# Experts in blocks of 128 rows with accumulation in the output, and modulation pieces in three buffers, in a hybrid decoder layer on eight cores

### What is the reference?

```python
cond = jax.nn.silu(c)
mod = cond @ w_ada[l] + b_ada[l]          # (2048) @ (2048, 12288): 24 pieces of 512 columns
sh_a, sc_a, gt_a, sh_m, sc_m, gt_m = [m[:, None, :] for m in jnp.split(mod, 6, axis=-1)]
h = rmsnorm(x, norm_mix_g[l]) * (1.0 + sc_a) + sh_a
x = x + gt_a * hybrid_mixer(h, ...)
h = rmsnorm(x, norm_ffn_g[l]) * (1.0 + sc_m) + sh_m
x = x + gt_m * hier_moe(h, ...)
...
# hier_moe: best of 4 groups, best 2 of its 8 experts, per token
g_sel = jnp.argmax(g_logits, axis=-1)
e_in = jnp.take_along_axis(e_logits, g_sel[:, None, None], axis=1)[:, 0]
top_p, top_i = lax.top_k(jax.nn.softmax(e_in, axis=-1), TOP_K)
hg = jnp.einsum('td,edf->tef', t, w_gate_e[sl])   # D 2048, F 512
hu = jnp.einsum('td,edf->tef', t, w_up_e[sl])
act = jax.nn.silu(hg) * hu * comb[:, sl, None]
out = out + jnp.einsum('tef,efd->td', act, w_down_e[sl])
```

### Which lines change?

The modulation pieces from 8 on alternate between three buffers, two of which lie where attention and mLSTM outputs will be; the context's gate, key and first head weights are issued before the norm's work is over. The query work of a head is cut into more turns. The expert stage takes 47 steps of 128 rows: 32 experts and 15 extra steps. Gate and up now have the token rows as the stationary operand, so their product is transposed on TensorE before down; down lags one step. The middle x goes to D_out, and each step's rows are added to D_out by an accumulating indirect DMA, one after the other. The final sum is gone.

```diff
 H = 8
 EPS = 1e-6
 N_EXP = 32
-CAP = 256
-N_UNIT = 7
-NBLK = 2 * N_EXP + 2 * N_UNIT
+CAP = 128
+N_UNIT = 15
+NBLK = N_EXP + N_UNIT
 NOWHERE = 4095
 DFF = 512
...
-        badab_l = A.get(512, F32, parts=1)
+        wada_l = [x.rearrange("p h t -> p (h t)").rearrange("p (k n) -> p k n", n=512) for x in (oaT, hmT)] + [A.get(KC * 512, BF16, shape=[KC, 512])]
+        rowb_l = [A.get(512, F32, parts=1) for _ in range(3)]
+        badab_l = [A.get(512, F32, parts=1) for _ in range(3)]
 
         cosC = A.get(T, BF16, parts=64)
         sinC = A.get(T, BF16, parts=64)
 
         def later_pool(g, n):
-            if n > 8:
-                g.wait_ge(*W("pe_adl", "mm", n - 1))
-            g.dma_start(out=wada_l.rearrange("p (a k) n -> p a (k n)", a=4), in_=w_ada[n].rearrange("p (a n) -> p a n", a=4)).then_inc(*J("wadl", n))
-            later_gate_pool(g, n - 1)
-            g.dma_start(out=badab_l, in_=b_ada[0:1, n * 512:(n + 1) * 512]).then_inc(*J("badl", n))
+            m = n % 3
+            if n >= 11:
+                later_gate_pool(g, n - 3)
+            if n == 10:
+                g.wait_ge(*W("pe_ada", "col", 7))
+            g.dma_start(out=wada_l[m].rearrange("p (a k) n -> p a (k n)", a=4), in_=w_ada[n].rearrange("p (a n) -> p a n", a=4)).then_inc(*J("wadl%d" % m, n))
+            g.dma_start(out=badab_l[m], in_=b_ada[0:1, n * 512:(n + 1) * 512]).then_inc(*J("badl%d" % m, n))
 
         def later_gate_pool(g, n):
 
-            if n >= 8:
-                g.wait_ge(*W("v_adl", "row", n))
+            g.wait_ge(*W("v_adl", "row", n))
             if 8 <= n < 12 or 20 <= n < 24:
                 gg = n - 8 if n < 12 else n - 16
-                g.dma_start(out=gt_d[0:1, gg * 512:(gg + 1) * 512], in_=rowb_l).then_inc(*J("gt", n))
+                g.dma_start(out=gt_d[0:1, gg * 512:(gg + 1) * 512], in_=rowb_l[n % 3]).then_inc(*J("gt%d" % (n % 3), n))
 
         def later_end_pool(g):
-            later_gate_pool(g, 23)
+            for n in (21, 22, 23):
...
+        GATES = ("gt0", 21), ("gt1", 22), ("gt2", 23)
 
         def later_pe(pe, n):
             later_mm_pe(pe, n)
@@ -324,9 +328,9 @@
...
         def later_mm_pe(pe, n):
             b = take(pe)
-            pe.wait_ge(*W("wadl", n))
+            pe.wait_ge(*W("wadl%d" % (n % 3), n))
             for kc in range(KC):
-                i = pe.matmul(bank(b, parts=1), cond[:, kc:kc + 1], wada_l[:, kc, :], start=(kc == 0), stop=(kc == KC - 1))
...
@@ -336,19 +340,19 @@
                 b = take(pe)
                 pe.wait_ge(*W("v_adl", "row", n))
                 for j in range(4):
-                    i = pe.matmul(bank(b)[:, j:j + 1], rowb_l[0:1, j * 128:(j + 1) * 128], ones_f[0:1, 0:1])
...
 
         def later_row_dve(v, n):
             v.wait_ge(*W("pe_adl", "mm", n))
-            v.wait_ge(*W("badl", n))
-            if 12 <= n - 1 < 20:
-                v.wait_ge(*W("pe_adl", "col", n - 1))
-            elif n > 8:
-                v.wait_ge(*W("gt", n - 1))
-            v.tensor_tensor(rowb_l, bank(pe_bank["adl", n], parts=1), badab_l, ALU.add).then_inc(*I("v_adl", "row", n))
+            v.wait_ge(*W("badl%d" % (n % 3), n))
+            if 12 <= n - 3 < 20:
+                v.wait_ge(*W("pe_adl", "col", n - 3))
+            elif n >= 11:
+                v.wait_ge(*W("gt%d" % (n % 3), n - 3))
+            v.tensor_tensor(rowb_l[n % 3], bank(pe_bank["adl", n], parts=1), badab_l[n % 3], ALU.add).then_inc(*I("v_adl", "row", n))
...
+        CTX_PIECES, OWN_PIECES = {1: 8, 2: 9, 3: 10, 5: 11, 6: 12}, {1: 21, 3: 22, 5: 23}
+
         def ctx_pool(g):
-            for n in range(8, 13):
+            later_pool(g, 8)
+            later_pool(g, 9)
+            later_pool(g, 10)
+            after(g, ("v_rope", "end"), ("a_rope", "end"))
+            gate_pool(g, "gc", tab_c)
+            kv_pool(g, "kc", kv_c)
+            later_pool(g, 11)
+            ctx_head_w_pool(g, 0)
+            for n in range(12, 15):
                 later_pool(g, n)
-            after(g, ("a_nc", "xs", 7), ("pe_nc", "tr", 7, 1))
-            gate_pool(g, "gc", tab_c)
-            after(g, ("v_gc", "gates"))
-            ctx_head_w_pool(g, 0)
-            kv_pool(g, "kc", kv_c)
+            after(g, ("a_nc", "xs", 7), ("pe_nc", "tr", 7, 1), ("v_gc", "gates"))
             for hh in range(H):
                 if hh + 1 < H:
                     ctx_head_w_pool(g, hh + 1)
                 if hh == 0:
                     after(g, ("v_kc", "pss", 1), ("pe_kc", "pss", 1))
                 ctx_head_halo_pool(g, hh)
...
         def own_pool(g):
             after(g, ("v_mc", "st", 7, 7), ("a_mc", "sb", 7), ("pe_mc", "u", 7, 7))
+            later_pool(g, 23)
+            gate_pool(g, "go", tab_o)
             kv_pool(g, "ko", kv_o)
             g.dma_start(out=wcq, in_=kview(w_in, C_CQ, C_CQ + 512)).then_inc(*J("wcq", "all"))
-            for n in range(21, 24):
-                later_pool(g, n)
-            after(g, ("a_no", "xs", 7), ("pe_no", "tr", 7, 1), ("v_no", "hT", 7, 1))
-            gate_pool(g, "go", tab_o)
             later_end_pool(g)
-            after(g, ("pe_adl", "mm", 23), ("v_adl", "row", 23), ("gt", 23))
+            after(g, ("pe_adl", "mm", 23), *GATES)
             head_pack_pool(g, 0)
             for i in range(4):
...
-        TURNS = "tmtmtmttmttm" + "".join("ttt" + ("m" if j < 10 else "") for j in range(10)) + "tt"
+        TURNS = "tmtmtmtmttmttm" + "tttm" * 9 + "ttttt"
...
                     v.tensor_tensor(qt1, qt1, qt2, ALU.add).then_inc(*I("v_at", "t", hh, tg))
+
+                def query_norms(tg):
+                    sl = slice(tg * 512, (tg + 1) * 512)
                     v.wait_ge(*W("a_at", "r", hh, tg))
                     if hh:
                         v.wait_ge(*W("pe_at", "s", hh - 1, 1, 15))
@@ -1561,11 +1575,11 @@
                     v.wait_ge(*W("v_at", "t", hh, tg))
                     v.tensor_tensor(qrT[:, sl], qt1, qr_[0:64, :], ALU.mult).then_inc(*I("v_at", "q", hh, tg))
 
...
+                for tg in range(2):
+                    queries(tg)
+                    yield
+                    query_norms(tg)
+                    yield
                 for kg in range(4):
...
         steps = []
         for e in range(N_EXP):
             steps.append(("e", e))
-            if e % 4 == 3 and e // 4 < N_UNIT:
-                steps.append(("u", e // 4))
+            if e % 2 and e // 2 >= 1:
+                steps.append(("u", e // 2 - 1))
         NS = len(steps)
+        assert NS == NBLK
         A.top = moe_top
...
+        pieces = []
+        for s in range(NS + 1):
+            pieces += ([(s, "g"), (s, "u")] if s < NS else []) + ([(s - 1, "d")] if s else [])
+        at_piece = {x: i for i, x in enumerate(pieces)}
+
+        def place(s):
             k, n = steps[s]
-            return 2 * n + blk if k == "e" else 2 * N_EXP + 2 * n + blk
+            return n if k == "e" else N_EXP + n
 
...
             slot = i % NR
             if i >= NR:
-                g.wait_ge(*W("pe_moe", KIND[(i - NR) % 3], (i - NR) // 3))
+                was, k = pieces[i - NR]
+                g.wait_ge(*W("pe_moe", k, was))
             k, at = steps[s]
...
         def gather_pool(g, s):
             if s >= NS:
                 return
-            if s >= 2:
-                g.wait_ge(*W("pe_moe", "tr", s - 2))
-            for blk in range(2):
-                g.indirect_dma_start(out=xg[s % 2][blk], out_offset=None, in_=xs_d,
-                                     in_offset=bass.IndirectOffsetOnAxis(ap=tabs[:, place(s, blk), 0:1], axis=0),
-                                     bounds_check=bound["x"], oob_is_err=False).then_inc(*J("xg%d%d" % (s % 2, blk), s))
+            if s >= NX:
+                g.wait_ge(*W("pe_moe", "tr", s - NX, 1))
+            g.indirect_dma_start(out=xg[s % NX], out_offset=None, in_=xs_d,
+                                 in_offset=bass.IndirectOffsetOnAxis(ap=tabs[:, place(s), 0:1], axis=0),
+                                 bounds_check=bound["x"], oob_is_err=False).then_inc(*J("xg%d" % (s % NX), s))
 
         def scatter_pool(g, s):
-            for blk in range(2):
-                g.wait_ge(*W("v_moe", "y", s, blk, 3))
-                g.indirect_dma_start(out=y_d, out_offset=bass.IndirectOffsetOnAxis(ap=tabs[:, place(s, blk), 1:2], axis=0),
-                                     in_=yb[s % 2][blk], in_offset=None, bounds_check=bound["y"], oob_is_err=False).then_inc(*J("ysc%d%d" % (s % 2, blk), s))
+
+
+            if s == 0:
+                after(g, ("xmid0", 6), ("xmid1", 7))
+            g.wait_ge(*W("v_moe", "y", s, 3))
+            if s:
+                g.wait_ge(*W("ysc%d" % ((s - 1) % NY), s - 1))
+            g.indirect_dma_start(out=out_d, out_offset=bass.IndirectOffsetOnAxis(ap=tabs[:, place(s), 0:1], axis=0),
+                                 in_=yb[s % NY], in_offset=None, bounds_check=bound["x"], oob_is_err=False, compute_op=ALU.add).then_inc(*J("ysc%d" % (s % NY), s))
...
```

(191 more changed lines are left out.)

106 lines of the change are left out of this document (39 added, 67 removed).

### What does the profiler show before the change?

One profiled execution on the slowest core, in us unless ns is written; L12 is line 12 of the kernel. 1 busy time (PEld: TensorE's weight loads), 2 busy tenths in 40 slices (PEclk: granted clock), 3 DMA queues, 4 the chain that ended last, 5 costly groups with the idle time before them and its releaser, 6 DMA issues.

```text
span 3434.6 us, 42028 instructions; the slowest of 8 cores (3408.7 to 3434.6 us)
## 1 busy us (share of the span) xinstructions
PE 2496.7 (73%) x15089; PEld 1387.3 (40%) x15256; DVE 1032.8 (30%) x1856; ACT 1039.0 (30%) x1804; POOL 476.6 (14%) x641
## 2 busy tenths in 40 slices
PE   3345883577677777777489997728878989999970
PEld 1112441233323232332134443316656766767750
DVE  3422442322322323332211123442212223232324
ACT  0311212235446445644411111203323333333320
POOL 1000000100000000000001100023222332333300
PEclk8667996788888788888699998858989999999995
DMA  9854868697999999999979985378999999999979
GB/s 159 183 90 67 147 124 177 100 113 104 125 116 128 124 120 120 127 125 113 112 103 125 124 114 144 115 186 190 210 231 232 224 219 230 224 225 232 217 209 327
DMA packets 157160, 545.81 MB, mean 159 GB/s; under 512 B 47904, under 2 KB 112032, under 8 KB 127968
## 3 DMA queue, kind: packets, MB, share of 16 engines
q0 software_dynamic: 140976, 455.87, 78.6%
q1 hardware_dynamic: 14832, 78.86, 7.9%
q10 hardware_dynamic: 1152, 8.39, 0.6%
HBM read 942.58 MB, written 203.73 MB: 334 GB/s over the span
## 4 chain that ended last, share of the span: by engine, by line
PE 52%; DMA 21%; ACT 10%; DVE 6%; issue 5%; another core or an unknown queue 3%; POOL 1%; ACTq 0%; DVEq 0%; SPq 0%; POOLq 0%
PE ps L501 22%; PE ps L2080 11%; DMA big<-D_w_ada 4%; DMA big<-D_xs,big 4%; ACT big L2111 4%; DMA big<-D_w_pab 3%; PE ps L1715 3%; DMA D_y<-big 3%; PE ps L329 2%; PE ps L2094 2%; DMA big<-D_y 2%; PE ps L1461 2%; PE ps L1446 2%; DMA big<-D_w_up_e 1%
## 5 line engine op out<-in xcount | busy, mean ns | idle before, releaser
L501 PE MATMUL ps<-big 128*128 128x512 bf16 (+3 forms) x3823 | 879.9, 388 | 181.4 <-DVE big L1560 88.6
L501 PEld LDWEIGHTS ps<-big 128*128 128x128 bf16 (+2 forms) x3904 | 378.8, 101 | 655.9 <-issue 258.5
L2080 PE MATMUL ps<-big 128*128 128x256 bf16 x4992 | 566.8, 276 | 48.8 <-DVE big L2146 23.3
L2080 PEld LDWEIGHTS ps<-big 128*128 128x128 bf16 x4992 | 493.2, 99 | 125.4 <-issue 57.0
L2111 ACT ACTIVATE big<-ps,big 128x256 bf16<-128x256 bf16 x624 | 288.9, 599 | 373.4 <-PE ps L2060 370.9
L2146 DVE SCALAR_TENSOR_TENSOR big<-ps,big 128x512 f32<-128x512 f32 x312 | 224.0, 748 | 240.1 <-DMA D_y<-big 140.7
L2094 PE MATMUL ps<-big 128*128 128x512 bf16 x1209 | 275.0, 380 | 15.2 <-ACT big L2111 9.5
L2139 DVE TENSOR_TENSOR big<-ps,big 128x512 bf16<-128x512 f32 x78 | 54.0, 692 | 529.6 <-PE ps L2080 498.8
L2094 PEld LDWEIGHTS ps<-big 128*128 128x128 bf16 x1248 | 118.5, 98 | 161.1 <-issue 33.0
L1533 ACT ACTIVATE big<-ps,big 128x512 bf16<-128x512 f32 x224 | 138.5, 638 | 79.4 <-PE ps L1446 79.4
L329 PE MATMUL ps<-big 128*1 128x512 bf16 x256 | 81.6, 490 | 104.8 <-DMA big<-D_w_ada 104.5
(11 more groups left out here) (317 smaller groups left out, 2415.4 us busy)
## 6 DMA issues: line engine op xcount, KB each, us to landing
big<-D_w_ada POOLq DMA_DIRECT2D x24, 2048.0 KB, 16.0
D_bf_up<-D_w_up_e POOLq DMA_DIRECT2D x16, 2048.0 KB, 76.0
D_bf_gate<-D_w_gate_e POOLq DMA_DIRECT2D x16, 2048.0 KB, 83.4
D_bf_down<-D_w_down_e POOLq DMA_DIRECT2D x16, 2048.0 KB, 74.2
big<-D_w_gate_e POOLq DMA_DIRECT2D x16, 2048.0 KB
big<-D_bf_up POOLq DMA_DIRECT2D x16, 2048.0 KB
big<-D_w_down_e POOLq DMA_DIRECT2D x16, 2048.0 KB
big<-D_bf_gate POOLq DMA_DIRECT2D x16, 2048.0 KB
```

The lines of the kernel that those rows point to most:

```text
L501: i = pe.matmul(bank(b)[0:m, 0:n], w[:, kc, m0:m0 + m], rhs[:, kc, t0:t0 + n], start=(kc == 0), stop=(kc == nk - 1))
L2080: i = pe.matmul(bank(b)[:, h * CAP:(h + 1) * CAP], w[:, kc, fc * 128:(fc + 1) * 128], xgT[s % 2][:, kc, :], start=(kc == 0), stop=(kc == K ...
```

### What were the times without the change?

| what | value |
|---|---|
| time, median of 3 (lowest, highest) | 3450.95 us (3447.53, 3567.18) |
| the profiled execution: its time, its span | 3436.14 us, 3434.6 us |
| the eight cores' spans | 3408.7 to 3434.6 us |
| busy, PE / DVE / ACT / POOL | 73% / 30% / 30% / 14% |
| HBM read, written | 942.58 MB, 203.73 MB: 334 GB/s |
| w_ada waits of the chain, context's norm | 19.32, 16.03, 15.51, 14.87 us |
| w_ada waits of the chain, own norm | 15.92, 12.85 us |
| 0 to 125 us: DMA share, GB/s | 0.98, 167 |
| expert stage, start of the first weight matmuls | 2333.42 us |
| three steps of that stage in a row start their down matmuls | 2835.61, 2858.70, 2881.80 us |
| last matmuls start, their length; end of the span | 3332.17, 6.85 us; 3434.6 us |
| last stretch 3350 to 3434 us: PE busy, DMA share, GB/s | 0.00 us, 0.96, 331 |

### What was expected?

It took single-buffered loads to bound the start and weight loads the experts, about 31.5 us an expert. 3451 - 65 - 45 - 10 + 20 = 3351 us; predicted 3350 us, between 3245 and 3450.

### What happened to the run time?

Slower: a run takes 2.2% more time than it did.

The changed kernel took 3588.55 us in the median of 4 executions (3520.38 to 3656.48), the kernel before 3449.24 us in the same comparison. The ratio is 1.0219, interval 1.0186 to 1.0252: slower, clear of the noise, though the interval leaves open whether by more than 2%. The profiled execution took 3524.56 us.

The account below looks back on a forecast made before the run.

Parts of the forecast that it names:

- the count of second loads: Expert stage: an expert over 128 rows reloads its weights, about 40 us; two or three on the slowest core add 100 us.
- the reads of the accumulating store: Expert stage: reads for the accumulation come on top of the 32 experts' weights, about 1,000 us; no separate size given.
- 20 us for experts and end together: Expert stage and end: with the accumulation's reads, the two together come out about 20 us worse.
- the 80 us of the final sum: End of the kernel, from 3339 us on: the final sum goes, 80 us saved.
- The prediction's own way to the other side: Expert stage: six experts of one core exceed 128 rows, accumulating stores delay weights; 200 us more, about 3530 us; slower by over 2%: 0.14.
- halving the rows would halve the work of TensorE: Expert stage: half the rows make a PE step about 12 us instead of 23.1 us, but off the path.
- The start: Up to 700 us: single-buffered w_ada loads and key-weight wait, 146 us together, partly hidden by three buffers and earlier loads.
- the context's norm: Start: part of the context's waits remains at 12.6 us a piece; 65 us taken off.
- the own norm: Start, the own norm: three buffers and earlier weight loads hide waits; 45 us taken off.
- the heads: Heads: the finer turns may give 10 us.
- the base: Whole kernel: the starting time of the sum, 3451 us.

### Why was the prediction wrong?

**The main cause.** The kernel became slower because an expert with more than 128 rows now reads its three weight matrices again, once for each further 128 rows, in a stage that is bound by weight loads. Call this a second load. With all second loads left out the kernel took 3270.42 us, 5.1% less than the kernel before, and the changed kernel's slowest core fell from 3523.0 to 3256.5 us. Each load costs 38 to 42 us. The slowest core has seven of them, the fastest two; with blocks of 256 every core had one, as the bytes of its DMA queue say. With one put back, the kernel without them would stand at about 3308 us, an estimate from these numbers, still below the 3449 us of the kernel before.

**The step that failed** was the count of second loads. The prediction put "two or three such experts on the slowest core", 100 us. The price was right, since three pieces of 12.6 us were taken as "about 40 us" and the runs showed 38 to 42. The count had no row behind it, and it counted experts, where an expert reads again for every further 128 rows. Measured were seven loads, six more than before. At 38.1 us that is 229 us, where the prediction had 100. The spans of the cores before, which lay within 26 us, said nothing about it: rows between 129 and 256 of an expert were free there. A second term was put at nothing: the prediction named the reads of the accumulating store, but its 20 us for experts and end together are the 100 us of loads less the 80 us of the final sum, with nothing left for the adding, which measured 80 us on the slowest core.

The prediction's own way to the other side, six such experts together with stores that hold the weight queue back, gave 3530 us, and the profiled execution took 3524.56 us. In part that is luck. The loads were about as many as it said (seven), but the waits for the stores cost nothing that a run could show; the adding itself did, which it had not priced. This way was given too small a chance for something that depends on the routing and is taken at its maximum over eight cores.

**The weights bind, not TensorE.** That halving the rows would halve the work of TensorE and gain little by it was right. A step went from 23.1 to 11.5 us of matmuls, but TensorE then waits for weights, with the DMA share still 0.98 to 1.01. With the second loads left out, core 6 needs 1013 us from the first token transposes to the last matmul; the kernel before, with twice the matmul time in a step, needs 1016 us there. Both were near their limits before: TensorE was 94% busy from 2700 to 2900 us and waited for weights on core 6 only 18.6 us in the stage, so that the weights alone set its pace was not shown by that trace. The granted clock of TensorE was 0.98 in a stretch of the kernel before where it was 94% busy and 0.73 in one of the changed kernel where it was 45% busy and waited for weights; what that clock costs no run took apart. The Trainium skill (HBM Reference, Specifications (TRN2)) puts the share of a core whose pair also streams at about 358 GB/s, so a piece of 4.2 MB in float32 would take 11.7 us and three 35 us, an estimate from that page. This case measured somewhat less: 331 GB/s in the last stretch of the kernel before, and 38 to 42 us for three pieces.

**The accumulating store** was named as extra reads and had no price in the sum. With overwriting in its place the slowest core took 3442.8 us instead of 3523.0 us, so the adding costs 80 us there (36 to 88 us over the other executions) and 68 us in the mean of the seven cores that kept their number of loads. This mean is more than the 51 us that 16.8 MB take at 331 GB/s; where the rest goes no run shows. It gives back most of what the dropped final sum saved. The end did shrink: from the last matmul to the end of the slowest core it was 95.6 us before and is 9.9 us now, 86 us saved, where the prediction had 80. The Trainium skill (DMA: Bandwidth & Descriptors, Rules for kernel authors) says that an accumulating DMA reads its destination and writes it later, with nothing held in between, and that one must wait for the earlier one. The kernel waits so, and no run here adds without waiting, so none shows what would be lost. The wait itself is not the cost where the store does not add: with plain stores to separate places and no wait between them, the profiled execution took 3467.77 us, no less than with the wait kept.

**The start** gave less than forecast: the prediction had 65 us in the context's norm, 45 us in the own norm and 10 us in the heads, 120 us together. The experts' first transposes come 66 to 100 us earlier, 83 us in the mean, and the kernel before with only this part of the change took 3358.10 us. On core 4, where it is 100 us, 45 us are gained by the time the own norm waits for its tokens, and 90 us when the product after it starts. So the own norm was priced right at 45 us, and the context's part came to 45. There the DMA share rose from 0.62 to 1.05, and one wait of 45.33 us for w_ada remained beside 49.45 us for the tokens.

**The sum as it should have been,** on core 6: 3417.3 us before; 86 less by the new start (3331.6 us with that alone); 229 more for six further second loads; 80 more for the adding; 86 less for the end. That is 3554 us, against 3523.0 measured. The 31 us between them stay open: they may be the shorter steps of TensorE, and they are also no more than the adding's price on this core varies between executions. Against the forecast of 3351 us, the loads miss by 129 us, the adding by 80 us and the start by 34 us; the end (6 us), the base (core 6 took 3417 us and not 3451) and the open 31 us go the other way.

### What carries over to other kernels?

Where weights are the bottleneck, as here, a smaller row block saves compute time that is off the path and turns every overflow into a second weight load: price one load (bytes over the rate of the busy stretch) and count the overflows of the worst core, one for every further block of an expert, from the real routing before choosing the block. A per-core byte count of the DMA queue shows how often a run-time branch was taken, even where no engine waits for it. When a final pass is replaced by accumulation in memory, price the read-modify-write above the plain read of its bytes and measure it apart.

### What did the runs show that was not expected?

- Accumulating 16.8 MB of float32 rows cost 68 us in the mean of seven cores over storing them plainly, though the queue's byte count does not move (493.55 and 493.54 MB on core 6): the reads of the destination appear in no figure of the queue. The page's line for the whole memory does not show them either: it says 1001.76 MB read with the adding, without it, and with all second loads left out. So it does not count what really arrives, and the 334 GB/s over the span of the kernel before, which come from the same line, are no measured rate.
- A wait of 551 us on the GpSimd, the largest of its stage, was worth nothing in the run that took it away together with the adding. The GpSimd then waited for ring buffers instead (253.5, 210.7 and 107.4 us), and the DMA engines were as busy as with the wait.
- The kernel before had one second load on every core as well, visible only as 6.3 MB against the run without any. It hid among equal spans.
- The number of loads is not quite fixed by the inputs: core 0 had four in the changed kernel and five with only the store changed (474.70 and 480.97 MB). An expert at the edge of 128 rows would do this; no run shows the row counts.
